# A second attention layer and its expert choice, moved in pieces between the slots of one long gather

## The chip, the cores and the metric

One NeuronCore of one Trainium2 chip runs the whole program. The metric is the device time of one execution in microseconds. Three executions of the kernel before took 2626.95, 2627.26 and 2642.89 us (median 2627.26).

## The reference

Two transformer blocks of depth 2 run one after the other on 256 tokens of width 1024, in float32. The first block (sparse attention, forgetting attention, two MLPs of width 4096) is the same in both kernels and takes the first 1000 us or so; it is left out here. The second block has two layers; each is a mixer, a layer norm, a mixture of very many experts ("PEER"), and a second layer norm:

```python
def second_block(x, c, ...):
    for i in range(2):
        shift, scale, gate = ada_mod(c, ada_w[i, 0], ada_b[i, 0])
        h = x * scale + shift
        f = short_conv_mixer(h, ...) if i == 0 else diff_attention(h, ...)
        x = layer_norm(ALPHA * x + gate * f, ln_g[i, 0], ln_b[i, 0])
        shift, scale, gate = ada_mod(c, ada_w[i, 1], ada_b[i, 1])
        h = x * scale + shift
        f = peer_ffn(h, peer_w_q[i], peer_sub_keys[i], peer_u[i], peer_v[i])
        x = layer_norm(ALPHA * x + gate * f, ln_g[i, 1], ln_b[i, 1])

def peer_ffn(...):                 # for each token, 8 heads
    s = (h @ w_q) . sub_keys       # two halves, 128 scores each
    idx = top 16 of the 16 x 16 sums of the two top-16 lists
    g = softmax(top scores)
    out = sum over 8*16 experts of g * gelu(h . u[idx]) * v[idx]
```

`diff_attention` is causal attention with 8 heads; each head has two softmaxes over 64-wide queries and keys, whose weighted difference multiplies 128-wide values, and the output is normalised per head.

## The kernel before, in words

Tokens are cut in two tiles of 128 (a "token tile" t is 0 or 1). An expert is a row of 2048 floats (u beside v, 8 KB). A **slot** is one (token tile, head, rank): 128 tokens each fetch the expert of that rank, 1 MB by one indirect DMA that POOL issues (`gather`, L437). A layer has 256 slots, the first 128 for token tile 0. The fetched slot lies in one of RING = 8 buffers, and POOL may issue slot s only when slot s - 8 has been used (semaphore `slot_used`). For each slot, in this order: DVE takes the dot product with the token rows (`dot`, L1831), ACT computes gelu, the gated coefficient and a diagonal matrix of it (`gelu`, L1239, L1242, L1243), and PE multiplies the diagonal with the v half into two PSUM banks (`slot`, L830; two matmuls of 128x512 float32, four instructions in the trace). So PE's end of a slot frees its buffer.

DVE also picks the experts: `select_head` for head n + 2 is run in pieces between the dots of head n (its `pump` calls). Once in 16 slots ACT changes its function table from gelu to exp and back (`gate_exp`).

Each engine runs its own program in order, and the stages of the second block follow each other: convolution mixer, layer norm, PEER layer 0 (L825 on PE; the query product `G_PQ` first, the gathers begin near its end), layer norm, attention mixer for both token tiles together (q, k, v tiles `G_QKV`, 16 attention items, output product `G_WO`), layer norm, PEER layer 1, layer norm, output. Products with weights use tiles of 1024 x 512 weights (2 MB, four chunks of 512 KB), loaded by SP into a ring of two (`wring`); a new tile is loaded when the tile two back has been used (`lin_done`). Each product is a sum of three fast terms: ACT rounds the weights to a high part (`split_hi`, L1003), DVE or POOL takes the low part (`split_lo`, L1403, L424), and PE runs three matmuls of 256 columns (L471 to L473). During the attention mixer no gather is under way.

Of the kernel before, what the change touches and what calls it, by code (L numbers as in the profile page):

```python
# [19 lines left out]
F32 = mybir.dt.float32  # L20
# [34 lines left out]
STEPS = 2 * PEER_HEADS  # L55
# [14 lines left out]
G_PQ = [55, 67]  # L70
N_TILES = 71


CHUNK_FREE = {G_KI: (1, 2, 4, 4), G_KV: (1, 2, 4, 4)}
CHUNK_FREE.update({g: (2, 2, 4, 4) for g in (G_BV, G_BV + 1, G_QKV + 4, G_QKV + 5)})
# [33 lines left out]
def build(nc, xT_in, w_stream, wf_in, ada_w, tab_in, vec_in, alibi_in, subkeys, experts, lam_in, subln_in, out):  # L109
    ctx = ExitStack()  # L110
    with ctx:
# [18 lines left out]
        wfh = sb("wfh", [P, KC, HEADS], F32R)  # L130
        whi = sb("whi", [P, CPT, KC, P], F32R)
        at = -(-nc.sbuf_base // 32) * 32
        hT = sb("hT", [P, KC, T])
        hTl = twin("hTl", [P, KC, T], at)
        hTh = sb("hTh", [P, KC, T], F32R)
        tab = sb("tab", [P, N_TAB])
# [95 lines left out]
        pqT = peer(2, 2, SEQ)  # L232
        hrow = peer(2, D)
# [36 lines left out]
        m = carve(3 * KC * SEQ)  # L270
        dq = m(KC, SEQ)
        dk = m(KC, SEQ)
        dv = m(2, D)
        hf = carve(3 * KC * SEQ)(KC, SEQ)
        assert m.at[0] <= RINGN
        m = carve(RINGN)
        d_sm = m(4, SEQ)
        d_p = m(4, SEQ)
        d_a0 = m(2, SEQ)
        d_a = m(2, SEQ)  # L280
        d_at = m(2, 2 * P)
# [5 lines left out]
        d_o = m(2, D)  # L287
        d_o2 = m(2, D)
# [9 lines left out]
        sublns = m(P)  # L298

        xa2 = hT[:, :, 0:SEQ]  # L300
# [5 lines left out]
        def vcol(name, i=0, n=1):  # L306
# [4 lines left out]
        causal = table("causal")  # L311
        x2 = xT[:, :, N_META:T]
# [30 lines left out]
        mod_ready, xa_ready = sem("mod_ready"), sem("xa_ready")  # L343
# [11 lines left out]
        d_qk, d_v, d_s, d_smd, d_nm, d_exp, d_ad, d_ptd, d_ptc, d_pvd, d_oc, d_sqd, d_ssd, d_rtd, d_on = (  # L355
            sem("d_qk"), sem("d_v"), sem("d_s"), sem("d_smd"), sem("d_nm"), sem("d_exp"), sem("d_ad"), sem("d_ptd"),
# [28 lines left out]
        items_d = [(r, h) for r in range(2) for h in range(A_HEADS)]  # L385
# [7 lines left out]
        def _(sp):  # L393
# [12 lines left out]
            sp.wait_ge(ln_done, 4 * KC)  # L406
            sp.dma_start(out, x2).then_inc(out_done, 16)
            sp.wait_ge(out_done, 16)
# [3 lines left out]
        def _(pool):  # L412
# [13 lines left out]
            for layer in range(2):  # L426
                g0 = G_PQ[layer]

                def gather(s):

                    n, r = s // PK, s % RING
                    turn = (2 * SLOTS * layer + s) // RING
                    if s % PK == 0:
                        pool.wait_ge(idx_ready, STEPS * layer + n + 1)
                    if turn:
                        pool.wait_ge(slot_used[r], turn)
                    pool.indirect_dma_start(  # L437
                        g_ring[:, r], None, experts[layer],
                        bass.IndirectOffsetOnAxis(idx[:, s // SLOTS, s % SLOTS:s % SLOTS + 1], 0)).then_inc(g_landed[r], 16)

                for c in range(CPT):
                    split_lo(g0 + 1, c)
                pool.wait_ge(hrow_done, 4 * layer + 4)
                for s in range(RING):
                    gather(s)
                    if s % 2:
                        split_lo(g0 + 2, s // 2)
                for c in range(CPT):
                    split_lo(g0 + 3, c)
                for s in range(RING, 2 * SLOTS):  # L450
                    gather(s)
# [3 lines left out]
        def _(pe):  # L455
# [354 lines left out]
            def layer_norm(i):  # L810
# [4 lines left out]
                for kc in range(KC):  # L815
                    pe.wait_ge(xn_ready, (0, 16, 24, 40)[i] + kc + 1)
# [7 lines left out]
            def peer_layer(layer):  # L824
                def slot(s):  # L825

                    t, r = s // SLOTS, s % RING
                    pe.wait_ge(diag_ready, 2 * SLOTS * layer + s + 1)
                    for b in range(2):
                        last = mm(banks[2 * t + b][:, :], diag[:, r], g_ring[:, r, D + b * TILE_N:D + (b + 1) * TILE_N],  # L830
                                  start=s % SLOTS == 0, stop=s % SLOTS == SLOTS - 1)
                    last.then_inc(slot_used[r], 1)

                def turn_f(t):

                    for c in range(KC):
                        if c % 4 == 0:
                            pe.wait_ge(f_copied, 4 * layer + 2 * t + c // 4 + 1)
                        last = nc.tensor.transpose(banks[4 + 2 * t + c // 4][:, (c % 4) * P:(c % 4 + 1) * P],
                                                   frow[:, c * P:(c + 1) * P], ident)  # L840
                        if c % 4 == 3:
                            last.then_inc(ft_done, 1)
# [3 lines left out]
                for h in range(PEER_HEADS + 1):  # L846
                    if h < PEER_HEADS:

                        for c in (2 * h, 2 * h + 1):
                            g = G_PQ[layer] + c // CPT  # L850
                            if c >= 4:
                                pe.wait_ge(pq_copied, 16 * layer + c - 3)
# [1251 lines left out]
```

## Time and profile before

| what | value |
|---|---|
| time of the profiled execution | 2643.78 us |
| its span, first to last instruction | 2641.8 us |
| median of three timed executions | 2627.26 us |
| PE busy | 2226.3 us (84%) |
| DVE busy | 1677.9 us (64%) |
| ACT busy | 1113.8 us (42%) |
| POOL busy | 649.1 us (25%) |
| DMA, chain that ended last: gathers | 34% |
| DMA packets moved | 742.66 MB, of them the gathers' queue 587.24 MB |
| PE clock granted, mean | 0.925 |

Times are us from the start of the span unless the text says otherwise. Engines: PE is TensorE, DVE VectorE, ACT ScalarE, POOL GpSimd, SP the queue that issues weight loads. A matmul's end is modelled in the profile, so a busy PE is not PE at its peak. The clock is a share of full speed (2.4 GHz).

### The profile page before, as it was taken

What the parts mean: (1) busy time and instruction counts of PE and PEld (TensorE: products, weight loads), DVE (VectorE), ACT (ScalarE), POOL (GpSimd) and SP (SyncE); (2) the same over time, 40 slices, a digit from 0 to 9 for tenths busy, and PEclk for the clock granted to TensorE, in tenths of its full rate; (3) what the DMA queues carried; (4) which work ended last, traced back from release to release, by engine and by line L of the source; (5) the groups of instructions that cost most, each with busy time, mean ns of one, the idle gap of its engine ahead of it and who ended that gap; (6) DMA issues with size and microseconds to landing.
All of it is one profiled execution on the core that took longest, in us unless ns stands there. A gap on an engine that the chain in (4) does not pass through costs nothing.

```text
span 2641.8 us, 30239 instructions
## 1 busy us (share of the span) xinstructions
PE 2226.3 (84%) x10668; PEld 1465.6 (55%) x10668; DVE 1677.9 (64%) x3715; ACT 1113.8 (42%) x2737; POOL 649.1 (25%) x636
## 2 busy tenths in 40 slices
PE   7678999999999998887787877789688887787786
PEld 7546999876999997522222222277683222222222
DVE  4774667554676666577676666456665766666655
ACT  4343543532453433444444444345344444444443
POOL 0000000000001003444444444300054444344341
PEclk8768999985899988999999999987899999999999
DMA  5223577532557644899999999933258999999995
GB/s 202 78 88 125 172 246 246 184 136 80 179 187 286 236 150 152 315 421 422 421 421 421 421 422 419 401 92 105 66 207 353 421 422 421 422 421 421 422 421 220
DMA packets 130924, 742.66 MB, mean 281 GB/s; under 512 B 14432, under 2 KB 16224, under 8 KB 64992
## 3 DMA queue, kind: packets, MB, share of 16 engines
q0 software_dynamic: 87552, 587.24, 54.5%
q1 hardware_dynamic: 42512, 152.12, 17.5%
q8 instruction: 78, 1.28, 0.2%
q10 hardware_dynamic: 720, 1.51, 0.2%
q14 instruction: 62, 0.51, 0.1%
HBM read 739.76 MB, written 1.05 MB: 280 GB/s over the span
## 4 chain that ended last, share of the span: by engine, by line
PE 46%; DMA 34%; DVE 10%; ACT 5%; issue 3%; POOL 2%; SPq 0%; DVEq 0%; POOLq 0%; ACTq 0%
DMA arena<-experts,arena 34%; PE bank L471 10%; PE bank L473 10%; PE bank L472 10%; PE bank L830 7%; DVE arena L1831 3%; PE bank L586 2%; POOL arena L437 1%; ACT arena L1243 1%; PE bank L573 1%; PE bank L615 1%; ACT arena L1242 1%; PE bank L552 1%; ACT whi L1003 1%; POOL wlo L424 1%
## 5 line engine op out<-in xcount | busy, mean ns | idle before, releaser
L830 PE MATMUL bank<-arena 128*128 128x512 f32 x2048 | 1015.3, 628 | 265.2 <-ACT arena L1243 265.1
L1831 DVE CUSTOM_DVE_ANT_0 arena<-arena 128x1024 f32<-128x1024 f32 x512 | 627.0, 1225 | 444.9 <-DMA arena<-experts,arena 444.7
L830 PEld LDWEIGHTS bank<-arena 128*128 128x128 f32 x2048 | 364.2, 194 | 909.5 <-ACT arena L1243 609.1
L437 POOL DMA_INDIRECT arena<-experts,arena x512 | 541.0, 1057 | 757.5 <-PE bank L830 704.9
L471 PE MATMUL bank<-hTh,whi 128*128 128x256 f32 (+1 forms) x1472 | 439.2, 298 | 52.7 <-DVE hTl L1412 42.6
L1403 DVE TENSOR_TENSOR wlo<-wring,whi 128x1024 fp32r<-128x1024 f32 x260 | 316.4, 1224 | 244.5 <-ACT whi L1003 243.8
L472 PE MATMUL bank<-hTl,whi 128*128 128x256 f32 (+1 forms) x1472 | 430.5, 292 | 0.0
L473 PE MATMUL bank<-hTh,wlo 128*128 128x256 f32 (+1 forms) x1472 | 430.1, 292 | 0.0
L1003 ACT CAST whi<-wring 128x1024 fp32r<-128x1024 f32 x284 | 295.9, 1047 | 239.7 <-PE bank L473 238.3
L1239 ACT ACTIVATE arena<-arena 128x1 f32<-128x1 f32 x512 | 103.6, 202 | 673.4 <-DVE arena L1831 672.5
L471 PEld LDWEIGHTS bank<-hTh,whi 128*128 128x128 f32 x1472 | 291.3, 198 | 66.7 <-issue 51.3
L472 PEld LDWEIGHTS bank<-hTl,whi 128*128 128x128 f32 x1472 | 291.6, 198 | 1.2 <-issue 1.0
L473 PEld LDWEIGHTS bank<-hTh,wlo 128*128 128x128 f32 x1472 | 291.9, 198 | 0.0
L1243 ACT ACTIVATE arena<-tab,arena 128x128 f32<-128x128 f32 x512 | 205.4, 401 | 16.7
L419 POOL DMA_DIRECT2D alibi<-ada_w x64 | 33.8, 529 | 574.8 <-DVE arena L1457 553.2
L1242 ACT ACTIVATE arena<-arena 128x1 f32<-128x1 f32 x512 | 150.8, 295 | 16.8
L424 POOL TENSOR_TENSOR wlo<-wring,whi 128x1024 fp32r<-128x1024 f32 x24 | 56.9, 2389 | 371.0 <-ACT whi L1003 370.9
L471 PE MATMUL bank<-h1h,whi 128*128 128x272 f32 (+1 forms) x512 | 147.0, 287 | 0.0
L472 PE MATMUL bank<-h1l,whi 128*128 128x272 f32 (+1 forms) x512 | 146.9, 287 | 0.0
L473 PE MATMUL bank<-h1h,wlo 128*128 128x272 f32 (+1 forms) x512 | 146.5, 286 | 0.0
L473 PEld LDWEIGHTS bank<-h1h,wlo 128*128 128x128 f32 x512 | 97.8, 191 | 0.0
L472 PEld LDWEIGHTS bank<-h1l,whi 128*128 128x128 f32 x512 | 97.6, 191 | 0.0
(253 smaller groups left out, 2473.2 us busy)
## 6 DMA issues: line engine op xcount, KB each, us to landing
wring<-w_stream SPq DMA_DIRECT2D x284, 512.0 KB, 3.6
alibi<-ada_w POOLq DMA_DIRECT2D x64, 512.0 KB, 4.9
arena<-ada_w POOLq DMA_DIRECT2D x32, 512.0 KB, 4.7
arena<-experts,arena POOLq DMA_INDIRECT x512, 15.3
xT<-xT_in SPq DMA_DIRECT2D x1, 1088.0 KB, 5.1
alibi<-alibi_in ACTq DMA_DIRECT2D x1, 1024.0 KB, 6.0
outT<-xT SPq DMA_DIRECT2D x1, 1024.0 KB, 4.6
tab<-tab_in SPq DMA_DIRECT2D x1, 831.0 KB, 6.6
```

The source lines that it names most:

```text
L424: nc.gpsimd.tensor_tensor(wlo[:, g % 2, c], wring[:, g % 2, c], whi[:, c].bitcast(F32), ALU.subtract).then_inc(lo_done, 1)
L437: pool.indirect_dma_start(g_ring[:, r], None, experts[layer], bass.IndirectOffsetOnAxis(idx[:, s // SLOTS, s % SLOTS:s % SLOTS + 1], 0)).t ...
L471: mm(dst, a[0], b[0], start=start, stop=False)
L472: mm(dst, a[0], b[1], start=False, stop=False)
L473: return mm(dst, a[1], b[0], start=False, stop=stop)
L830: last = mm(banks[2 * t + b][:, :], diag[:, r], g_ring[:, r, D + b * TILE_N:D + (b + 1) * TILE_N], start=s % SLOTS == 0, stop=s % SLOTS == ...
L1003: nc.scalar.copy(whi[:, c], wring[:, g % 2, c]).then_inc(hi_done, 1)
L1239: link(af(gel8[:, r:r + 1], act8[:, r:r + 1], ACT.Gelu))
L1242: link(af(coef8[:, r:r + 1], gel8[:, r:r + 1], ACT.Copy, scale=gate[:, s // SLOTS, s % SLOTS:s % SLOTS + 1]))
L1243: af(diag[:, r], ident, ACT.Copy, scale=coef8[:, r:r + 1]).then_inc(diag_ready, 1)
L1403: v.tensor_tensor(wlo[:, g % 2, c], wring[:, g % 2, c], whi[:, c].bitcast(F32), ALU.subtract).then_inc(lo_done, 1)
L1831: v.tensor_tensor_reduce(g_ring[:, r, 0:D], g_ring[:, r, 0:D], hrow[:, t], 1.0, 0.0, ALU.mult, ALU.add, act8[:, r:r + 1]).then_inc(dot_don ...
```

## The change

The gathers of both PEER layers become one sequence of N_SLOTS = 512 slots. Everything that stood between the two layers (layer norm, attention mixer, layer norm, the query product and sub-key scores of layer 1) is done per token tile, as a list of 56 parts. The parts for token tile 0 are spread over slots 128 to 255 (they are begun at slots 131 to 222), those for tile 1 over slots 256 to 383. The final layer norm of tile 0 is 6 parts in slots 384 to 511; that of tile 1 follows the last slot. PE, ACT and DVE each have a generator `mixer_parts(t)`; ahead of its own work for slot s each engine runs the parts that are due at s, the same part numbers at the same slot number on all three.

Inside a part, weight products are plain float32 (`half_tile`: token rows as the stationary operand, 512 weight columns moving, 8 matmuls for a weight tile), without high and low parts. All 12 weight tiles of mixer and query product are loaded twice, once for each token tile. Queries, keys and expert queries come out as rows and are turned by PE transposes (`turn_row`). The layer norm of a tile is a row of small steps on PE, DVE and ACT (`norm_parts`).

```diff
+PARTS_MIXER, PARTS_LAST = 56, 6
...
+def parts_due(s):
+    n = (0, PARTS_MIXER, PARTS_MIXER, PARTS_LAST)[s // SLOTS]
+    return max(0, min(n, (s % SLOTS - 3) * n // 92 + 1))
...
@@ SP @@
-            for g in range(N_TILES):
+            for g in range(N_LOADS):
...
-                    sp.dma_start(wring[:, g % 2, c], w_stream[g, c]).then_inc(w_landed[g % 2][c], 16)
+                    sp.dma_start(wring[:, g % 2, c], w_stream[g if g < N_TILES else g - BESIDE, c]).then_inc(w_landed[g % 2][c], 16)
...
@@ PE @@
+            def norm_parts(q):
+                pe.wait_ge(f_copied, 2 * q + 2)
+                turn_8(4, lambda c: frow[:, c * P:(c + 1) * P], ft_done)
+                yield
+                yield
+                pe.wait_ge(res2_done, q + 1)
+                for kc in range(KC):
+                    last = mm(banks[6][:, 0:P], table("ones_mean"), xnt[:, kc], start=kc == 0, stop=kc == KC - 1)
+                last.then_inc(mean2_done, 1)
+                yield
+                pe.wait_ge(sq3_done, q + 1)
+                for kc in range(KC):
+                    last = mm(banks[7][:, 0:P], table("ones_mean"), sqt[:, kc], start=kc == 0, stop=kc == KC - 1)
+                last.then_inc(var2_done, 1)
+                yield
+                yield
...
+            def half_tile(g, half, dst, lhs):
+                if half == 0:
+                    for c in range(CPT):
+                        pe.wait_ge(w_landed[g % 2][c], 16 * (g // 2 + 1))
+                for kc in range(4 * half, 4 * half + 4):
+                    last = mm(dst, lhs[:, kc], wring[:, g % 2, :, kc], start=kc == 0, stop=kc == KC - 1)
+                if half:
+                    last.then_inc(lin_done, CPT)
...
+            def mixer_parts(t):
+                g0 = G_QKV + BESIDE * t
+                yield
+                yield from norm_parts(2 * t)
+                for x in range(6):
+                    if 1 <= x <= 4:
+                        turn_row(10 * t + x, x - 1)
+                    if x >= 2:
+                        pe.wait_ge(row_copied, 10 * t + x - 1)
+                    half_tile(g0 + x, 0, banks[6 + x % 2][:, :], hfT)
+                    yield
+                    half_tile(g0 + x, 1, banks[6 + x % 2][:, :], hfT)
+                    yield
...
+                for h in range(A_HEADS + 3):
+                    if h < A_HEADS:
+                        for p in range(2):
+                            k = 2 * (A_HEADS * t + h) + p
+                            if h:
+                                pe.wait_ge(d_smd, k - 1)
+                            g = slice(64 * p, 64 * p + 64)
+                            mm(banks[4 + p][:, 0:w], dq[g, h], dk[g, h, 0:w], start=True, stop=True).then_inc(d_s, 1)
+                    if 2 <= h < A_HEADS + 2:
+                        n = A_HEADS * t + h - 2
+                        pe.wait_ge(d_ad, n + 1)
+                        if h >= 4:
+                            pe.wait_ge(d_ptc, n - 1)
+                        for kt in range(t + 1):
+                            last = nc.tensor.transpose(banks[6 + n % 2][:, kt * P:(kt + 1) * P],
+                                                       d_a[:, n % 2, kt * P:(kt + 1) * P], ident)
...
+            for s in range(early, N_SLOTS):
+                for _ in range(parts_begun(s)):
+                    next(beside[s // SLOTS])
+                slot(s)
@@ ACT @@
+            def copy_row(g, n, dst):
+                act.wait_ge(lin_done, CPT * (g + 1))
+                nc.scalar.copy(dst, banks[6 + n % 2][:, :]).then_inc(row_copied, 1)
...
+                for h in range(A_HEADS + 3):
+                    if h < A_HEADS:
+                        for p in range(2):
+                            k = 2 * (A_HEADS * t + h) + p
+                            act.wait_ge(d_nm, k + 1)
+                            if h >= 2:
+                                act.wait_ge(d_ad, A_HEADS * t + h - 1)
+                            af(d_sm[:, k % 4, 0:w], d_sm[:, k % 4, 0:w], ACT.Exp, bias=d_nmx[:, k:k + 1],
+                               accum_out=d_sum[:, k:k + 1]).then_inc(d_exp, 1)
+                    if 2 <= h < A_HEADS + 2:
+                        n = A_HEADS * t + h - 2
+                        act.wait_ge(d_ptd, n + 1)
+                        if h >= 4:
+                            act.wait_ge(d_pvd, n - 1)
+                        nc.scalar.copy(d_at[n % 2][:, 0:w], banks[6 + n % 2][:, 0:w]).then_inc(d_ptc, 1)
+                    yield
...
+            for s in range(early, N_SLOTS):
+                for _ in range(parts_begun(s)):
+                    next(beside[s // SLOTS])
+                gelu(s)
@@ DVE @@
+            def norm_parts(q):
+                i, t = norm_of[q]
+                tile = slice(t * P, (t + 1) * P)
+                if q:
+                    dve.wait_ge(ln2_done, q)
+                link(v.tensor_scalar(xnt[:, :, :], x2[:, :, tile], ALPHA, None, ALU.mult))
+                yield
+                for c in range(KC):
+                    dve.wait_ge(ft_done, 2 * q + c // 4 + 1)
+                    last = v.scalar_tensor_tensor(xnt[:, c], banks[4 + c // 4][:, (c % 4) * P:(c % 4 + 1) * P],
+                                                  adaM[:, i, 16 + c:17 + c], xnt[:, c], ALU.mult, ALU.add)
+                last.then_inc(res2_done, 1)
+                yield
+                dve.wait_ge(mean2_done, q + 1)
+                v.tensor_tensor(xnt[:, :, :], xnt[:, :, :], banks[6][:, 0:P].unsqueeze(1).to_broadcast([P, KC, P]), ALU.subtract).then_inc(xc2_done, 1)
+                yield
+                yield
+                dve.wait_ge(rt3_done, q + 1)
+                dve.wait_ge(sq3_done, q + 1)
+                link(v.reciprocal(rinv[:, 0, 0:P], rt[:, 0, 0:P]))
+                v.tensor_tensor(xnt[:, :, :], xnt[:, :, :], rinv[:, 0, 0:P].unsqueeze(1).to_broadcast([P, KC, P]), ALU.mult).then_inc(xs_done, 1)
+                if i < 3:
+                    dve.wait_ge(xs_done, q + 1)
+                    for c in range(KC):
+                        last = v.tensor_scalar(hfT[:, c], xnt[:, c], both_g[:, i - 1, c:c + 1], both_b[:, i - 1, c:c + 1], ALU.mult,
+                                               ALU.add)
+                    last.then_inc(mod2_ready, 1)
+                yield
...
+                for h in range(A_HEADS + 3):
+                    n = A_HEADS * t + h
+                    if h < A_HEADS:
+                        for p in range(2):
+                            k = 2 * n + p
+                            dve.wait_ge(d_s, k + 1)
+                            if k >= 4:
+                                dve.wait_ge(d_ad, n - 1)
+                            v.tensor_tensor_reduce(d_sm[:, k % 4, 0:w], banks[4 + p][:, 0:w], alibi[:, h, SEQ - w:SEQ],
+                                                   HD ** -0.5, -3.0e38, ALU.add, ALU.max, d_mx[:, k:k + 1]).then_inc(d_smd, 1)
+                        dve.wait_ge(d_smd, 2 * n + 2)
+                        v.tensor_scalar(d_nmx[:, 2 * n:2 * n + 2], d_mx[:, 2 * n:2 * n + 2], -1.0, None, ALU.mult).then_inc(d_nm, 2)
...
+            def tick():
+                s = done[0]
...
+                for _ in range(parts_begun(s)):
+                    next(beside[s // SLOTS])
+                dot(s)
```

Left out of the diff: the buffers that are placed over old ones (keys and values over the weights' high parts, and so on), the attention's end (copies of the output rows, a square, a per-head root, two scalings, eight transposes), the query product (4 tiles, each two half tiles, a `turn_row` and a sub-key product of four matmuls), and two small steps for lambda and the modulation constants. PEER layer 0 up to slot 127 is as before, without four low-part subtractions and one scaling on DVE.

## Rows read from the trace of the kernel before

**Rows 1.** Page, GB/s moved by DMA in 40 equal slices of the span.

```profile
GB/s 202 78 88 125 172 246 246 184 136 80 179 187 286 236 150 152 315 421 422 421 421 421 421 422 419 401 92 105 66 207 353 421 422 421 422 421 421 422 421 220
```

**Rows 2.** Busy time by stretch: length, busy us and instructions per engine, clock, DMA, GB/s.

```profile
1407.00:1725.00 318.00, 250.40 (x515) 88.75 (x513) 198.11 (x464) 134.03 (x407) 124.30 (x119) 0.99 0.98 406
1725.00:1939.00 214.00, 175.66 (x1185) 158.42 (x1186) 127.26 (x353) 95.61 (x204) 9.56 (x4) 0.83 0.30 96
1939.00:2618.00 679.00, 543.56 (x1305) 217.04 (x1304) 438.30 (x1069) 290.38 (x857) 287.82 (x264) 0.97 0.96 397
2618.00:2642.00 24.00, 8.59 (x40) 6.75 (x40) 14.09 (x41) 5.50 (x13) 0.00 (x0) 0.82 0.13 44
...
1815.00:1870.00 55.00, 36.77 (x171) 25.02 (x169) 41.02 (x173) 30.48 (x96) 0.00 (x0) 0.65 0.07 25
```

**Rows 3.** Chain that ended last: start, length, what; two gathers of one buffer.

```profile
1391.00 15.31 DMA arena<-experts,arena
...
1410.88 15.35 DMA arena<-experts,arena
```

**Rows 4.** Line L437 (gather), issue to landing.

```profile
DMA to landing us min/median/max: 5.6/15.3/16.9
```

**Rows 5.** Chain again: ten slots of PE with nothing to wait for.

```profile
1996.01 17.45 PE bank L830 x40
```

**Rows 6.** Groups by line, PE: count, busy us, mean ns, idle before.

```profile
L865 PE MATMUL bank<-arena 128*128 128x128 f32 x120 | 15.8, 274 | 0.0
...
L839 PE MATMUL bank<-tab,arena 128*128 128x128 f32 x32 | 4.4, 279 | 1.4 <-ACT arena L1257 1.4
```

**Rows 7.** Groups by line, DVE, from 1720 to 2642.

```profile
L1831 DVE CUSTOM_DVE_ANT_0 arena<-arena 128x1024 f32<-128x1024 f32 x257 | 314.8, 1225 | 224.9 <-DMA arena<-experts,arena 224.8
...
L1970 DVE TENSOR_TENSOR arena<-arena 128x1024 f32<-128x1024 f32 x2 | 2.5, 1226 | 0.1
```

**Rows 8.** Timeline after a table change: start, length, engine, line, operation, idle before.

```profile
2384.47 1.28 ACT L1239 ACT_TABLE_LOAD   x1
...
2385.76 0.20 ACT L1239 ACTIVATE arena<-arena 128x1 f32<-128x1 f32 x1
...
2386.78 10.55 PE L830 MATMUL bank<-arena 128*128 128x512 f32 x20 [2.01 <-ACT arena L1243]
```

**Rows 9.** Timeline at the end of layer 0's last slot.

```profile
1722.98 1.98 PE L830 MATMUL bank<-arena 128*128 128x512 f32 x4 [0.48 <-ACT arena L1243]
...
1725.00 1.07 ACT L1257 COPY arena<-bank 128x512 f32<-128x512 f32 x2 [2.07 <-PE bank L830]
```

**Rows 10.** Timeline of attention items of token tile 0.

```profile
1819.86 0.72 PE L937 MATMUL bank<-arena 64*128 64x128 f32 x8 [2.73 <-ACT arena L1337]
1820.60 0.28 DVE L1945 CUSTOM_DVE_ANT_0 arena<-bank,alibi 128x128 f32<-128x128 f32 x1
...
1821.11 0.40 ACT L1348 ACTIVATE arena<-arena 128x128 f32<-128x128 f32 x1 [1.40 <-DVE arena L1948]
...
1823.55 0.40 ACT L1348 ACTIVATE arena<-arena 128x128 f32<-128x128 f32 x1 [0.75 <-DVE arena L1948]
...
1824.40 0.24 ACT L1357 COPY arena<-bank 128x128 f32<-128x128 f32 x1
```

**Rows 11.** Timeline of attention items of token tile 1.

```profile
1834.63 0.51 ACT L1348 ACTIVATE arena<-arena 128x256 f32<-128x256 f32 x1 [1.27 <-DVE arena L1948]
...
1835.73 0.24 ACT L1357 COPY arena<-bank 128x128 f32<-128x128 f32 x1
...
1842.95 1.23 PE L937 MATMUL bank<-arena 64*128 64x256 f32 x4
...
1844.21 0.42 DVE L1945 CUSTOM_DVE_ANT_0 arena<-bank,alibi 128x256 f32<-128x256 f32 x1 [1.37 <-PE bank L937]
```

**Rows 12.** Timeline at the per-head root of the attention output.

```profile
1858.28 2.34 DVE L1966 TENSOR_REDUCE arena<-arena 128x8 f32<-128x1024 f32 x2 [3.76 <-ACT arena L1365]
1859.21 1.28 ACT L1368 ACT_TABLE_LOAD   x1
```

More of the change, by code:

```diff
@@ L298, in build @@
         sublns = m(P)
-        xa2 = hT[:, :, 0:SEQ]
+        both_g, both_b = m(2, KC), m(2, KC)
         def table(name):
@@ new lines, in slot @@
+            def slot(s):
+                t, r = s // SLOTS % 2, s % RING
+                pe.wait_ge(diag_ready, s + 1)
+                if s % SLOTS == 0 and s >= 2 * SLOTS:
+                    pe.wait_ge(sc_copied, 8 * (s // SLOTS))
+                for b in range(2):
+                    last = mm(banks[2 * t + b][:, :], diag[:, r], g_ring[:, r, D + b * TILE_N:D + (b + 1) * TILE_N],
+                              start=s % SLOTS == 0, stop=s % SLOTS == SLOTS - 1)
+                last.then_inc(slot_used[r], 1)
@@ L890, in _, with last_parts @@
+            def last_parts(t):
+                yield
+                yield from norm_parts(4 + t)
             h2 = parts(hTh, hTl, 0, SEQ)
@@ L987, in _ @@
+            beside = [None, mixer_parts(0), mixer_parts(1), last_parts(0)]
+            for s in range(early, N_SLOTS):
+                for _ in range(parts_begun(s)):
+                    next(beside[s // SLOTS])
+                slot(s)
+            for _ in last_parts(1):
+                pass
         @block.scalar
@@ new lines, in gate_exp, with copy_rows @@
+            def gate_exp(n):
+                act.wait_ge(ts_shift, n + 1)
+                af(gexp[:, n % 2], ts_[:, n // PEER_HEADS % 2, n % PEER_HEADS], ACT.Exp, bias=gmax[:, n % 2:n % 2 + 1],
+                   accum_out=gsum[:, n % 2:n % 2 + 1]).then_inc(ts_exp, 1)
+            def copy_rows(b, q):
+                if q:
+                    act.wait_ge(ft_done, 2 * q)
+                nc.scalar.copy(frow[:, b * TILE_N:(b + 1) * TILE_N], banks[frow_bank[q] + b][:, :]).then_inc(f_copied, 1)
@@ new lines, in _ @@
+            gate_exp(1)
+            act.wait_ge(sk_done, PEER_HEADS)
+            act.dma_start(skT, subkeys[1]).then_inc(sk_landed, 16)
+            beside = [None, mixer_parts(0), mixer_parts(1), last_parts(0)]
+            for s in range(early, N_SLOTS):
+                for _ in range(parts_begun(s)):
+                    next(beside[s // SLOTS])
+                gelu(s)
+                if s % PK == 2 and PK < s < (TURNS - 1) * PK:
+                    gate_exp(s // PK + 1)
+                if s == LAM_AT:
+                    act.wait_ge(lam_sum, 1)
+                    af(lexp, lsum, ACT.Exp).then_inc(lam_exp, 1)
@@ L1382, in _ @@
+            for _ in last_parts(1):
+                pass
         @block.vector
@@ L1879, in _, with wait_only @@
+            def wait_only():
+                pass
             for n in range(KC + 2):
@@ L1982, in _chunked @@
+            for _ in last_parts(1):
+                pass
 def _chunked(a):
```

792 lines of the change are left out of this document (389 added, 403 removed).

## The prediction, on record before the changed kernel ran

> **What bounds the kernel now.** I read the DMA rate first, then the busy time by stretch, then the chain that ended last, then single lines and the timeline. The rate [rows 1] shows two plateaus at 421 GB/s with a valley of about four slices between them. The plateaus are the two gathers, the valley is the attention mixer. By stretch [rows 2] the valley is 214 us (1725 to 1939) at 96 GB/s, and the gathers run at 406 and 397 GB/s with PE's clock at 0.97 to 0.99. In the chain one buffer starts a gather at 1391.00 and the next at 1410.88 [rows 3], 19.88 us for eight slots, so **2.484 us a slot**, which is 1 MB at 421 GB/s. Of each round 15.3 us are the transfer and its queue, 4.6 us are dot, gelu and PE. A gather alone can land in 5.6 us [rows 4], so in the plateaus the queue is deep: DMA is the bound, and about 10 us of delay in the engines costs nothing before the queue runs dry. The engines have room, if each can work ahead: PE needs 17.45 us for ten slots with nothing to wait for [rows 5], 0.436 us an instruction and **1.745 us a slot**.
>
> **What goes.** The 214 us of valley, and the ramp of the second gather: 679 us for 256 slots [rows 2] against 256 x 2.484 = 636, so 43 us. The tail of 24 us works on half the columns but in coarser steps; I put it at 22. Together 259 us.
>
> **What comes, on DMA.** 24 weight tiles of 2.1 MB at 421 GB/s are 24 x 4.98 = 120 us; two of these are loaded within the gather of layer 0 already. If DMA stayed the bound, the 128 slots with a mixer would take 318 + 60 = 378 us. The sum is then 1407 (end of slot 127: 1725 - 318 [rows 2]) + 2 x 378 + 318 + 22 = 2503 us of span, 139 less than 2641.8. So the question is whether the engines let DMA run in those two stretches. They break even where the stretches take (2641.8 - 1747) / 2 = **447 us each**.
>
> **What comes, on PE.** For one token tile: 12 weight tiles x 16 instructions x 0.436 = 83.7 us (a half tile moves 512 columns like a slot). 128-column instructions cost 15.8 / 120 = 0.132 us, transposes 4.4 / 32 = 0.1375 us [rows 6]: two norms (8 transposes and 32 instructions each) 10.6 us, 48 other transposes 6.6, sub-keys 32 instructions 4.2. That is 105 us without attention. The parts are begun over 92 slots, 1.643 slots a part; 92 slots are 160.5 us of PE. Work alone would be near 280 us there against 288 of DMA (92 x 2.484 + 60): balanced, with no reserve for waits.
>
> **What comes, as waits: the step that decides.** Every engine runs the part ahead of its own work for that slot. Where DVE or ACT wait for PE in the part of slot s, PE has done slot s - 1 and next wants the diagonal of s, which DVE and ACT can only make after their part. Work ahead is impossible at such a slot, and PE stands still for the length of their part, and for dot and gelu.
>
> Prices. From the start of gelu to the start of PE is 1.02 us, and a table load is 1.28 us with the activation right behind it [rows 8]. From the end of PE's work (1722.98 + 1.745) to ACT's start is 0.27 us, a copy of 128x512 is 0.55 (1.07 for two) [rows 9]. A dot is 1.31 with its read, an elementwise pass of 128x1024 1.23 [rows 7].
> - An **ACT copy that waits for PE** costs PE 0.27 + 0.55 + 1.02 = 1.84 us. There are 6 for q, k, v, 2 for the output product, 8 in the query product and 1 last score copy: 17 x 1.84 = 31.3 us; two double copies (expert rows, turned output) at 2.36 each, 4.7.
> - A **norm**: at the mean, 0.27 + subtract 1.25 + dot 1.3 + 1.02 = 3.9; at the variance, 0.27 + root 0.4 + reload gelu 1.28 + 1.02 = 2.95; at the scaling, ACT's eight passes make it late by about 1.5. Two norms 16.7 us.
> - The end of attention (square, sum, root with two loads, two scalings): three parts, about 1.8 each, 5.4. The exp of `gate_exp`, 3.1 us on ACT every 16 slots, no longer hidden behind spare PE time: 6 times about 1, 6.
> - Together 64 us.
>
> **Attention**, eight heads, one part each. From one slot's start on PE: slot 1.745; scores to DVE 0.74 (1819.86 to 1820.60); two reductions and the negation to exp 0.82 (0.51 in the rows for one, and 0.31 for the second); exps to copy 0.85 and copy 0.24 [rows 10]; gelu's table 1.28; 1.02. Sum 6.7 to 6.8, and 0.643 slots without a part at 1.745: 7.95 us a head, 63.6 for eight. For tile 1 scores take 1.26, reductions 0.28 more, exps to copy 1.10, copy 0.12 more [rows 11]: 9.1 a head, 73. Exp's own table load is hidden: a load doesn't stand behind the wait, since ACT's began at 1859.21 while the sum it needed (2.34 for two, from 1858.28) ended near 1859.45 [rows 12]. Three parts after the heads: 13. So 77 and 86 us for 18 slots, where DMA needs 45: more than half of the loss.
>
> **Sum.** Inside a stretch: 74 slots x 1.745 = 129.1, PE 105, waits 64, attention 77 and 86: 375 and 384 us. The other 36 slots are DMA-bound again, 89.4 us, less the 10 us that the full ring gives: 454 and 464. PE's clock: 0 if it stays at the gather's 0.97; in the old attention stage it was 0.65 [rows 2], which is half more on PE's 95 us of work in both attention stretches (36 slots and 32 us of its own), up to 47 us. I take 10, since half of that time PE is full and the gather's rows are nearer. Span: 1747 + 454 + 464 + 10 = **2675**, 33 us over 2641.8. The profiled execution (2643.78) is 16.5 us over the median; I carry the difference: 2627.3 + 33 = **2660 us**. Hidden at no cost: slots 384 to 511 with six parts 15 slots apart, each wait under 4 us and the ring good for 10; DVE (0.6 us a slot for the choice, 1.9 in all with the dot) and POOL (0.94 us an issue); the dropped splits, which lay beside DMA. The bounds on waits: nothing, if engines could run ahead (2503, above), and about 25% more, since latencies between engines were taken from the shortest rows: +50.
>
> The Trainium skill ("ScalarE: Activation LUTs", What ACT_TABLE_LOAD costs) puts a change of table set at about 2.66 us, load and drain, not 1.28. Here 1.28 us lie between load and activation and no drain is seen [rows 8]; an estimate by that page would add 1.38 us at some 24 exposed reloads, 33 us.
>
> **Rivals.**
> - **Not slower but faster: the ring absorbs the waits.** DMA has 8 buffers; if waits come while DMA has a backlog (weights take their share exactly in the product parts), they overlap with transfers. For it: by work alone the stretches balance (280 against 288), and the waits of 1.84 us fall between half tiles. Against it: the ring holds 10 us once, and the stretch is over by more than that already after q, k, v (six times a tile of 7.0, 3.3 slots of 1.745, four transposes and a wait of 1.84, 15.1 us, make 91 us where DMA needs 79). It decides below 447 us a stretch; with attention heads at ACT's own work (1.643 x 0.9 + 1.0 + 0.24 + 2.57 = 5.3 us) and half of the other waits hidden (64 of 128) the span is 2675 - 49 - 64 = 2562, so 2547 us; at most DMA alone, 2503, so 2488. The page "Perfetto Trace Analysis" of the Trainium skill (Optimization Strategy) says that regimes with different most-contended engines may gain from being interleaved; that is this rival's side, and [rows 1] show two such regimes.
> - **PE's clock falls in attention**, and small latencies add up: 37 us more for the clock's upper bound and 20 of latencies: 2717 us. For it: idle of 4 us in each head. Against: bursts of 1 to 2 slots between.
> - **No change that can be told**: waits a fifth smaller than priced, 2627 us.
> - **The gather isn't unbroken**: choosing head 0 of layer 1 begins at slot 224 on DVE, and the last scores are copied at slot 222. If they were late POOL would stand still; but slot 256 is issued at about 248, 14 slots after the choice is done. Under 3%, and it would end near 2700.
>
> **Numbers.** About 1% is what a measurement of this kernel can tell from no change. Forecast (waits as priced, 2635 to 2690) 0.45; ring absorbs 0.27; a fifth smaller 0.12; clock and latencies, with the last rival, 0.16. The lowest quarter of the forecast lies within 1%, so faster 0.27, same 0.25, slower 0.48. The range leaves out the far half of the faster rival and the far end of the clock's: 2560 to 2730; the forecast's own is 2635 to 2690.
>
> **What would show it.** GB/s in the slices of slots 128 to 383 well below 421 (by my sum about 50 MB of weights and 268 MB of experts in 919 us, 347), and back at 421 after slot 384; PE waiting for ACT's diagonal 2 to 4 us at a part; heads 8 and 9 us apart; no stretch with less than 50 GB/s up to the end. The steps fail if heads follow each other in 5 us, if the stretches take under 447 us, or if PE's clock there is below 0.9. A last slot before 2560 would mean that engines do run ahead.

## The result, and the profile after

The changed kernel took 2697.2 us (median of four runs, 2694.18 to 2703.53), the kernel before 2635.07 us beside it (four runs, 2626.95 to 2649.46). The ratio is **1.0233, interval 1.0175 to 1.0291**: 62 us slower. The whole interval lies above 1, so that it is slower is clear; whether by more than 2% is not. The forecast was slower, by 33 us, 2660 us in all. Its direction came true and so did most of its mechanism, and the loss is nearly twice as large: 2697 lies within the range of 2560 to 2730, but above the forecast's own 2635 to 2690.

The page of the changed kernel, in 40 equal slices (PE's granted clock in tenths, the DMA engines' busy share, and what they moved):

```profile
PEclk9758999978899989999999879999997999999998
DMA  5223576544467536999998859799894987999995
GB/s 212 63 86 133 172 260 225 174 140 160 151 238 281 187 107 259 378 422 421 422 421 329 335 205 368 300 365 422 348 356 159 363 313 289 422 421 421 421 422 234
```

The valley of [rows 1] at 96 GB/s is gone. In its place stand thirteen slices with ups and downs, most between 289 and 368 GB/s, one at 422, and the two low ones, attention, at 205 and 159; then 421 up to the last slice. That is the picture that was forecast (347 GB/s on average; 333 and 323 came, below). The same by stretch (columns: stretch and its length in us; busy time and count of PE, PE's weight loads, DVE, ACT, POOL; PE's granted clock; DMA's share; GB/s). The first two stretches are slots 131 to 258 and 259 to 386, each from one slot's diagonal to another's, and the third is slots 387 to 511:

```profile
1395.80:1873.40 477.60, 374.13 (x920) 164.08 (x920) 245.19 (x668) 193.94 (x530) 137.38 (x129) 0.93 0.86 333
1873.40:2353.30 479.90, 374.29 (x944) 165.45 (x944) 248.81 (x668) 196.56 (x531) 136.25 (x128) 0.94 0.84 323
...
2353.30:2668.00 314.70, 250.48 (x540) 94.31 (x540) 202.12 (x470) 140.42 (x418) 126.32 (x119) 0.98 0.99 412
```

The forecast gave these two stretches 454 and 464 us, and 10 for the clock over both: 928. They took **957.5**, 30 more, and these 30 are most of the 37 us by which 2697 misses 2660. From slot 131 to the end of the span the forecast had 1260.5 us, and 1296.5 were measured: besides the 30, some 4 us in slots 387 to 511 (2.52 us a slot instead of 2.484) and 2 where the tail was counted from. What comes before slot 131 took 19 us less in this execution than the forecast carried over. Of these, 13 lie ahead of the first diagonal, which ACT starts at 1064.57 here and at 1077.47 in the profiled execution of the kernel before. After slot 386 DMA is the bound again. No engine is full in the two stretches: PE 78%, DVE 51%, ACT 41%, DMA 86 and 84% by its own column. So waits set the pace. Who waits (engine, line, what for; us in all, times, the longest), from 1380 to 2400 us:

```profile
POOL arena L468 <- PE bank L863: 702.2, 252, 8.6
...
PE bank L863 <- ACT arena L1326: 221.7, 151, 4.5
...
ACT arena L1365 <- PE bank L898: 139.7, 16, 11.6
DVE arena L2008 <- PE bank L938: 131.3, 16, 27.6
...
ACT arena L1397 <- DVE arena L2011: 70.4, 16, 5.3
```

PE stands 222 us for ACT's diagonal of the next slot, while ACT stands 140 us for PE's product (L1365) and DVE 131 us for PE's scores (L2008): engines that wait for each other, at different times. POOL is only late because PE hasn't read the buffers. One head of the attention (start, length, engine, line, operation; idle before it and its releaser):

```profile
1567.14 0.49 PE L938 MATMUL bank<-dk,oT 64*128 64x128 f32 x4
...
1567.66 0.29 DVE L2008 CUSTOM_DVE_ANT_0 arena<-bank,alibi 128x128 f32<-128x128 f32 x1 [5.01 <-PE bank L938]
...
1568.48 0.40 ACT L1397 ACTIVATE arena<-arena 128x128 f32<-128x128 f32 x1 [4.99 <-DVE arena L2011]
...
1569.27 0.24 ACT L1404 COPY tab<-bank 128x128 f32<-128x128 f32 x1
1569.53 1.28 ACT L1321 ACT_TABLE_LOAD   x1
...
1570.82 0.20 ACT L1321 ACTIVATE arena<-arena 128x1 f32<-128x1 f32 x1
...
1571.84 2.82 PE L863 MATMUL bank<-arena 128*128 128x512 f32 x4 [3.72 <-ACT arena L1326]
...
1574.59 0.80 PE L938 MATMUL bank<-dk,oT 64*128 64x128 f32 x4
```

From the exp (1568.48) to PE's start at the next slot (1571.84) are **3.36 us**; the prediction's steps give 3.39 (0.85 + 0.24 + 1.28 + 1.02). The chain is as forecast, link for link. The miss is in the last two rows: the four instructions of the slot take 2.75 us until the next scores (1571.84 to 1574.59), where 1.745 was put in, and these scores take 0.80, where the scores of the head before (1567.14) took 0.49. PE had stood still for 3.72 us ahead of them. Not every head is like this one: the distances from head to head lie between 7.4 and 11.7 us. PE's granted clock in the heads' stretches is 0.73 (token tile 0, below) and 0.79 (tile 1):

```profile
1527.00:1596.40 69.40, 42.99 (x92) 18.06 (x92) 29.39 (x111) 35.83 (x86) 11.23 (x12) 0.73 0.54 196
```

Here are all pieces of a stretch, measured from one slot's diagonal to another's, beside the forecast's steps. The first number is the stretch with token tile 0, the second that with tile 1. The columns on the right belong to the experiments.

| piece (slots) | by the prediction | changed kernel | warm2 | lag1 | lag2 |
|---|---|---|---|---|---|
| first norm (10) | 31 | 37.1 / 35.1 | 33.8 / 33.8 | 27.8 / 28.0 | 27.8 / 27.7 |
| q, k, v (20) | 91 | 90.0 / 91.8 | 89.6 / 89.8 | 82.1 / 82.3 | 73.9 / 73.6 |
| attention (18) | 77 / 86 | 88.4 / 93.3 | 76.2 / 80.3 | 60.2 / 66.6 | 58.0 / 62.2 |
| its end (7) | 21 | 20.5 | 20.5 | 18.8 | 17.2 |
| output product (6) | 28 | 28.5 | 28.5 | 14.7 | 13.8 |
| second norm (8) | 28 | 33.6 / 32.3 | 31.0 / 29.3 | 29.2 | 29.1 |
| turning the expert rows (2) | 7 | 5.5 / 5.6 | 5.3 | 6.9 | 6.3 / 6.7 |
| query product (21) | 87.5 | 90.3 / 90.3 | 90.3 | 69.9 | 66.8 |
| the other 36 slots | 79.4 | 83.8 / 82.6 | 82.3 / 82.0 | 88.6 / 84.0 | 94.6 / 86.0 |
| stretch | 454 / 464, and 10 for the clock over both | 477.7 / 479.9 | 457.5 / 459.7 | 398.2 / 400.4 | 387.5 / 383.2 |

(The pieces by the prediction are without its 6 us a stretch for the exp of `gate_exp`, which fall into several pieces of the measured columns. With them they add up to 456 and 465, 1 to 2 us over the stretch by rounding.)

### The profile page after: what moved, and what is told of

It reads as the page before. It is cut to its first block, busy times and chain, and to the rows that moved or that the text cites. A ratio compares the mean times of both kernels' runs of the same rounds, so it can differ in the third digit from the quotient of the medians.

```text
span 2692.3 us, 29009 instructions
## 1 busy us (share of the span) xinstructions
PE 2245.2 (83%) x10076; PEld 1415.3 (53%) x10076; DVE 1599.2 (59%) x3619; ACT 1125.2 (42%) x2748; POOL 623.3 (23%) x624
## 3 DMA queue, kind: packets, MB, share of 16 engines
q8 instruction: 74, 1.21, 0.2%
## 4 chain that ended last, share of the span: by engine, by line
PE 58%; DMA 20%; ACT 10%; DVE 9%; issue 3%; POOL 1%; SPq 0%; ACTq 0%; DVEq 0%; POOLq 0%
DMA arena<-experts,arena 19%; PE bank L863 18%; PE bank L502 8%; PE bank L504 8%; PE bank L503 8%; PE bank L898 6%; DVE arena L2051 2%; ACT arena L1326 2%; ACT L1321 2%; ACT arena L1325 1%; PE bank L604 1%; PE bank L617 1%; PE bank L646 1%; ACT arena L1321 1%; PE bank L583 1%
## 5 line engine op out<-in xcount | busy, mean ns | idle before, releaser
L863 PE MATMUL bank<-arena 128*128 128x512 f32 x2048 | 1033.3, 642 | 342.3 <-ACT arena L1326 342.3
L1547 DVE TENSOR_TENSOR wlo<-wring,whi 128x1024 fp32r<-128x1024 f32 x224 | 272.9, 1224 | 195.4 <-ACT whi L1086 194.6
L502 PE MATMUL bank<-hTh,whi 128*128 128x256 f32 (+1 forms) x1152 | 339.5, 295 | 30.9 <-DVE hTl L1556 25.3
L504 PE MATMUL bank<-hTh,wlo 128*128 128x256 f32 (+1 forms) x1152 | 334.0, 290 | 0.0
L503 PE MATMUL bank<-hTl,whi 128*128 128x256 f32 (+1 forms) x1152 | 334.0, 290 | 0.0
L1086 ACT CAST whi<-wring 128x1024 fp32r<-128x1024 f32 x236 | 245.8, 1046 | 205.7 <-PE bank L504 204.2
L502 PEld LDWEIGHTS bank<-hTh,whi 128*128 128x128 f32 x1152 | 224.2, 195 | 40.1 <-issue 30.5
L504 PEld LDWEIGHTS bank<-hTh,wlo 128*128 128x128 f32 x1152 | 224.7, 195 | 0.0
L503 PEld LDWEIGHTS bank<-hTl,whi 128*128 128x128 f32 x1152 | 224.3, 195 | 0.6 <-issue 0.5
L454 POOL DMA_DIRECT2D alibi<-ada_w x64 | 33.8, 529 | 569.4 <-DVE arena L1601 547.7
L898 PE MATMUL bank<-wring,hfT 128*128 128x512 f32 x320 | 144.0, 593 | 0.0
```

Of the source, the lines that this page charges most:

```text
L502: mm(dst, a[0], b[0], start=start, stop=False)
L503: mm(dst, a[0], b[1], start=False, stop=False)
L504: return mm(dst, a[1], b[0], start=False, stop=stop)
L898: last = mm(dst, lhs[:, kc], wring[:, g % 2, :, kc], start=kc == 0, stop=kc == KC - 1)
L1086: nc.scalar.copy(whi[:, c], wring[:, g % 2, c]).then_inc(hi_done, 1)
L1547: v.tensor_tensor(wlo[:, g % 2, c], wring[:, g % 2, c], whi[:, c].bitcast(F32), ALU.subtract).then_inc(lo_done, 1)
```

## Experiments

Each ratio is against the kernel before, run beside it on the same chip.

**1. One slot late, and two.** ACT and DVE take their part of slot s only with slot s + 1 (or s + 2). PE and SP stay as they are. On ACT (on DVE the same, from slot 1 on):

```diff
-                for _ in range(parts_begun(s)):
-                    next(beside[s // SLOTS])
+                at = s - 1            # lag2: s - 2
+                for _ in range(parts_begun(at)):
+                    next(beside[at // SLOTS])
```

> ACT and DVE run the part of slot s one slot later than PE (ahead of their own work for slot s + 1), so at a part that waits for PE the diagonal of slot s is ready. Theory 1 (PE stands still at each such part for the other engines' part, dot and gelu, and its clock falls in the pauses): each of the about 35 waiting parts of a token tile gets one slot of PE work, 1.7 us, as cover; 60 us less per stretch, PE clock in the attention window from 0.77 towards 0.9, a head about 8 us, total 2530 to 2570 us. Rival 2 (the repeated weight loads make DMA the bound of the stretches): no change, 2697. Rival 3 (PE's own work for plain float32 products is the bound): no change, 2697.

> As before with two slots: theory 1: waits longer than one slot (the heads, the norms) get a second one as cover, 10 to 25 us less per stretch than with one slot, down to what DMA needs (378 us a stretch): 2490 to 2540 us in all. Rivals 2 and 3: no change, 2697.

Measured: lag1 2540.06 us, 0.9631 (0.9588 to 0.9673); lag2 2514.38 us, 0.9508 (0.9457 to 0.9559). The same instructions, 157 and 183 us less than in the changed kernel. One slot late saves 79 us a stretch, where 60 were expected. The first two stretches of lag2, and one of its heads:

```profile
1407.40:1794.90 387.50, 347.42 (x920) 153.91 (x920) 245.83 (x668) 195.29 (x530) 140.98 (x129) 0.98 1.00 411
1794.90:2178.10 383.20, 345.49 (x944) 155.25 (x944) 249.48 (x668) 197.58 (x530) 142.98 (x128) 1.00 0.99 404
```

```profile
1539.36 0.49 PE L938 MATMUL bank<-dk,oT 64*128 64x128 f32 x4
...
1541.19 1.98 PE L863 MATMUL bank<-arena 128*128 128x512 f32 x4 [0.86 <-ACT arena L1326]
...
1543.11 0.49 PE L938 MATMUL bank<-dk,oT 64*128 64x128 f32 x4
```

DMA is back at 404 to 411 GB/s, and between two heads PE stands 0.86 us instead of 3.72. PE has slot s in hand while ACT and DVE still work on what it gave them before. The granted clock rises too, from 0.93 and 0.94 to 0.98 and 1.00, so these savings contain what the clock gives back; experiments 3 and 4 show what the clock is worth by itself. So **the order in which ACT and DVE take the parts is the cause of the loss**: not the work, and not the mixing of gather and mixer as such. "The ring absorbs the waits" was wrong for the changed kernel and right for this order: the 2503 us of span that the prediction gave for DMA alone are 16 under lag2's 2518.7.

**2. Little data.** The weights' second passes load an eighth of their bytes; in the other seven eighths the products of token tile 1 use what lay there before.

```diff
-                    sp.dma_start(wring[:, g % 2, c], w_stream[g if g < N_TILES else g - BESIDE, c]).then_inc(w_landed[g % 2][c], 16)
+                    at = g if g < N_TILES else g - BESIDE
+                    if g < N_TILES:
+                        sp.dma_start(wring[:, g % 2, c], w_stream[at, c]).then_inc(w_landed[g % 2][c], 16)
+                    else:
+                        sp.dma_start(wring[:, g % 2, c, 0], w_stream[at, c][:, 0]).then_inc(w_landed[g % 2][c], 16)
```

> The second load of each of the 12 weight tiles moves an eighth of it (64 KB of each 512 KB), 22 MB less, nearly all of it in slots 256 to 383; the rest of the tile is what lay there. Rival 2: that stretch gets 50 us shorter (480 to 430). Theory 1 and rival 3: under 8 us, as DMA is idle for a sixth of it.

Measured: 2703.87 us in one run. Its second stretch:

```profile
1881.00:2363.40 482.40, 377.92 (x944) 166.80 (x944) 248.77 (x668) 196.62 (x532) 139.28 (x129) 0.93 0.76 285
```

285 GB/s instead of 323, and 482.4 us instead of 479.9: in this one run the bytes of the second loads cost the changed kernel nothing.

**3. Spare matmuls in the heads.** PE gets work without use where it would stand still. The results go to a bank that is written anew anyway.

```diff
+                    if h < 7:
+                        for _ in range(3):
+                            mm(banks[2 * t + 1][:, :], ident, tab[:, 0:TILE_N], start=True, stop=True)
```

> Three matmuls of 128x512 float32 on constants into a bank nobody reads are added on PE at the end of the parts of heads 0 to 6, where PE would stand still for 3.7 us. If the low clock (0.77) is a cost of its own, they keep the clock near 0.95 and a slot at 1.75 us instead of 2.8: 5 to 10 us less per stretch, 2680. If the pauses alone cost and the clock does not matter: no change, 2697. If PE's work is the bound: 14 x 2.6 = 36 us more, 2733.

Measured: 2676.88 us, 1.0146 (1.0100 to 1.0192), **20 us less with more work**. Its heads' stretch, and one head (L957 are the spare matmuls; lines behind them are numbered three higher):

```profile
1536.60:1591.30 54.70, 45.71 (x133) 19.14 (x131) 29.35 (x111) 35.82 (x85) 11.24 (x12) 1.00 0.68 250
```

```profile
1567.51 2.74 PE L957 MATMUL bank<-tab 128*128 128x512 f32 x6
...
1571.39 1.98 PE L863 MATMUL bank<-arena 128*128 128x512 f32 x4 [1.15 <-ACT arena L1329]
...
1573.31 0.49 PE L938 MATMUL bank<-dk,oT 64*128 64x128 f32 x4
```

The pause of 3.72 us is 1.15, filled by six instructions; the clock goes from 0.73 to 1.00, and the next slot lasts 1.92 us up to its scores instead of 2.75. The heads follow each other in **7.81 and 8.56 us** on average instead of 9.91 and 10.42. Forecast were 7.95 and 9.1: at the full clock the prices of the heads were right, and a little high for tile 1.

**4. The same at the norms' waits.** Two more spare matmuls behind the mean's and behind the variance's.

```diff
+                for _ in range(2):
+                    mm(banks[7][:, :], ident, tab[:, 0:TILE_N], start=True, stop=True)   # banks[6] at the variance
```

> The kernel with the three spare matmuls in heads 0 to 6, and two more after the mean and after the variance of each norm. If the norms' 35 to 37 us (31 by the sum) come from the clock, 0.86 in the first of them, they fall to 31 to 33 each and the time to 2660 to 2670. If not, the spare work adds up to 8 x 3.5 us in pauses of 3 to 4 us: no gain over 2677.

Measured: 2658.11 us, 1.0079 (1.0053 to 1.0104). All spare matmuls together save 39 us (the ratio falls by 0.0154, 41 us by that). The two stretches take 457.5 + 459.7 = **917.2 us**; the forecast without its term for the clock was 454 + 464 = 918. With the clock kept up, the sum holds to the microsecond. That it fits so closely is luck, since pieces are off both ways: the two norms together 6 and 4 over, the query product 3 over twice, attention 1 and 6 under.

**5. ACT alone late, DVE alone late.** One half of the edit of lag1 each.

> Only ACT runs its parts one slot late; DVE stays at PE's slot. By theory 1 the copies on ACT that wait for PE (about 21 a token tile) are covered, 36 us less per stretch, 2615 to 2640 us; the heads gain little, since DVE still takes its reductions and then the dot of slot s after PE's scores (0.7 + 0.6 + 0.9 + 1.3 + 1.0 us, as long as ACT's way was): 9 us a head or more. If the heads are held by ACT's table loads alone they fall to 7 us and the time to 2590.

> Only DVE runs its parts one slot late. By theory 1 nearly nothing is won, since ACT still stands between PE's part and the diagonal of the same slot in every waiting part: 2680 to 2700 us, heads 10 us. If DVE's order were the cause (dot behind its part) it would win as much as both engines late, 2540.

Measured: lag_act 2660.56 us, 1.0072 (1.0044 to 1.01), above the 2615 to 2640 that was forecast; lag_dve 2693.04 us, 1.0198 (1.0155 to 1.024), within 2680 to 2700. With ACT alone late the copies were covered as expected (q, k, v 79 and 84, output product 14.7, query product 72 us), but the heads went from 9.91 and 10.42 to 10.93 and 11.41, and the second norm from 33 to 38. One head of lag_act:

```profile
1559.44 0.74 PE L938 MATMUL bank<-dk,oT 64*128 64x128 f32 x4
...
1561.76 1.22 DVE L2052 CUSTOM_DVE_ANT_0 arena<-arena 128x1024 f32<-128x1024 f32 x1
...
1563.02 0.20 ACT L1321 ACTIVATE arena<-arena 128x1 f32<-128x1 f32 x1 [7.34 <-DVE arena L2052]
...
1564.03 2.93 PE L863 MATMUL bank<-arena 128*128 128x512 f32 x3 [3.37 <-ACT arena L1326]
```

DVE does its part of the head first and the slot's dot (L2052) only behind it, at 1561.76. ACT, which now wants to make the diagonal ahead of its exps, stands 7.34 us for this dot, and its exps come after it. A slot needs both DVE and ACT ahead of PE; late on one alone, the other keeps PE in step.

**6. No table change.** The exps become plain copies with bias, so that gelu's table needn't be loaded again in the heads.

```diff
-  af(d_sm[:, k % 4, 0:w], d_sm[:, k % 4, 0:w], ACT.Exp, bias=d_nmx[:, k:k + 1],
+  af(d_sm[:, k % 4, 0:w], d_sm[:, k % 4, 0:w], ACT.Identity, bias=d_nmx[:, k:k + 1],
```

> The two exps of each attention head are replaced by Identity with the same operands, so no function table is changed in a head and none is changed back for gelu (the attention weights are then no softmax). Theory 1: the reload of gelu's table, 1.28 us, leaves each of 16 heads' pauses, the load of exp's was hidden: 20 us less, and up to 10 more where the clock holds: 2667 to 2677. If each change costs 2.66 us: 42 us less, 2655. If the heads are not on the path: no change.

Measured: 2692.79 us, 1.0193 (1.0149 to 1.0237). That is 4 us less by the medians and 10 by the ratios, whose intervals overlap, so a gain is not shown; 20 to 30 were expected: missed. Why:

```profile
1565.24 1.22 DVE L2051 CUSTOM_DVE_ANT_0 arena<-arena 128x1024 f32<-128x1024 f32 x1
1565.30 0.24 ACT L1404 COPY rt<-bank 128x128 f32<-128x128 f32 x1
...
1566.51 0.20 ACT L1321 ACTIVATE arena<-arena 128x1 f32<-128x1 f32 x1 [0.96 <-DVE arena L2051]
```

ACT is through with the head at 1565.54 but waits 0.96 us for the dot, which DVE can only begin after its own part. Copy to activation is 1.21 us here and 1.55 in the changed kernel: of the 1.28 us of the load 0.34 was on the path in this head, and 16 times that would be 5 us. The two ways from the scores to the slot's diagonal, over ACT and over DVE, are nearly equally long.

**7. Half the product.** Each weight product does half of its matmuls.

```diff
-                for kc in range(4 * half, 4 * half + 4):
-                    last = mm(dst, lhs[:, kc], wring[:, g % 2, :, kc], start=kc == 0, stop=kc == KC - 1)
+                for kc in range(4 * half, 4 * half + 2):
+                    last = mm(dst, lhs[:, kc], wring[:, g % 2, :, kc], start=kc == 0, stop=kc == 5)
```

> Each half tile of the weight products in the two mixer stretches does 2 of its 4 matmuls (half the sum of each product is left out). Theory 1, PE's work and the waits stand one behind the other: 24 x 1.745 = 42 us less per stretch, 2613, with the waits as they were. Rival 2, DMA as the bound: no change. If PE's work lay partly beside the waits, under 30 us a stretch.

Measured: 2628.32 us, 0.9955 (0.9936 to 0.9975), 69 us less; 33 a stretch, where 42 were expected. Output product and query product gave what they should (6.9 and 13.4 us), q, k, v 12 and 15 instead of 21. There DMA takes over; the stretch of q, k, v of token tile 0:

```profile
1429.80:1507.60 77.80, 59.13 (x137) 24.82 (x136) 28.09 (x76) 27.82 (x79) 19.65 (x20) 0.93 0.99 402
```

77.8 us at 402 GB/s; the prediction had 79 us as DMA's need there. Where DMA leaves room, PE's work lies on the path in its full length.

**8. The parts spread wider.** Over 112 slots instead of 92.

```diff
-    return max(0, min(n, (s % SLOTS - 3) * n // 92 + 1))
+    return max(0, min(n, (s % SLOTS - 3) * n // 112 + 1))
```

> The 56 parts are begun over 112 slots, not 92. Theory 1: the pauses stay as many and as long, but 20 slots of each stretch that took DMA's 2.3 to 2.5 us now pass at PE's 1.745: 10 to 15 us less per stretch, 2667 to 2677; heads 0.6 us further apart. If the density of parts is what chokes the engines, more: under 2650.

Measured: 2657.8 us, 1.0083 (1.005 to 1.0116), 39 us less, more than forecast (2667 to 2677). The heads go at 10.36 and 10.89 us over more slots each; the 20 slots that moved in from the DMA-bound rest cost 1.25 us each in the first stretch and 1.45 in the second, where they had cost about 2.4. Less than their 1.745 us of PE work suggests that they also fill pauses; which ones is open.

**9. Two slots late, and what then bounds.** lag2 with little data, and lag2 with the parts over 108 slots.

> ACT and DVE two slots late, and the second loads cut to an eighth. With the pauses gone theory 1 has DMA as the bound (408 GB/s in both stretches with two slots late): the second stretch falls from 383 us by 25 to 45, which it did not do (480 and 482) where the engines paused. If what is left after two slots is still waiting between engines, it stays within 10 us of 383.

> ACT and DVE two slots late, parts over 108 slots. DMA needs 378 us a stretch and 385 are taken; more even weight loads give back at most that: 2500 to 2514 us. If DMA isn't the bound, 10 us less per stretch as in the kernel with 112 slots: under 2495.

Measured: lag2little 2493.86 us in one run; its second stretch falls by 7.6 us, to 375.6, where 25 to 45 were expected. So DMA isn't alone in bounding lag2. With the load gone DMA moves 364 GB/s and PE is busy for 347 of 378 us (1780 to 2158), and PE still waits 25 us for ACT's diagonal. What is left is then PE's work and short waits between engines, as the expectation's other branch had it (within 10 us of 383); the two are not told apart. lag2x: **2503.68 us, 0.9501 (0.9467 to 0.9534)**, the fastest, 5% under the kernel before and 7% under the changed one (each by its ratio). In its two stretches DMA stands at its bound and PE is busy for 89 and 92%:

```profile
1396.00:1781.70 385.70, 345.12 (x920) 155.76 (x920) 245.92 (x668) 197.01 (x531) 145.81 (x129) 0.98 1.01 412
1781.70:2160.90 379.20, 348.74 (x944) 159.27 (x944) 249.47 (x668) 198.89 (x532) 143.34 (x128) 0.98 1.00 408
```

Its span is 2500.1 us, 3 under the prediction's 2503 for DMA alone. The wider spread itself is not shown to be worth anything: the medians of lag2 and lag2x are 11 us apart, and their runs overlap.

## Why the prediction was right, and where it was off

- **What goes, and DMA's side: right.** The rate is 421 to 422 GB/s in the slices before slot 128 and after 386, as in [rows 1]. 378 us a stretch was DMA's need; lag2 and lag2x come to 379 to 388.
- **No work ahead at a slot with a part: right.** lag1 and lag2 show it, with 157 and 183 us.
- **Copies: right.** q, k, v 90.0 and 91.8 for 91; the output product 28.5 for 28; query product 90.3 for 87.5; end of attention 20.5 for 21; late by a slot, the output product takes 14.7.
- **Heads: prices right, clock missing.** 9.9 and 10.4 us measured for 7.95 and 9.1; with the clock kept at 1.00 it is 7.81 and 8.56. (The seven steps as priced give 6.7, and with 0.643 slots 7.8, so 7.95 was added up 0.1 too high.) The table load took what [rows 8] say: 1.28 us, and the activation right behind it (1569.53 to 1570.82). The drain of about 1.38 us that the Trainium skill ("ScalarE: Activation LUTs", What ACT_TABLE_LOAD costs) adds does not show in this trace.
- **PE's clock: the term that was mis-sized.** The prediction took **10 us** between 0 and 47, since PE is full for half of that time and the gather's rows were nearer. The spare matmuls show about **39 us**; by the pieces some 25 of them lie in attention and 10 in the norms. The pause was seen ("idle of 4 us in each head") and so was the clock of 0.65 in the old attention stage [rows 2], but the bursts of one or two slots between the pauses were counted against a fall. They do not keep the clock up: in the heads it is 0.73 and 0.79. The norms, for which there was no clock term, lost in the same way (37.1 and 33.6 us; 33.8 and 31.0 with spare matmuls). So 29 us are missing from this term, beside the 30 by which the two stretches ran over. The Trainium skill ("TensorE: Matmul & The Clock Gate", HAM oscillation) tells of kernels whose waits between groups of matmuls let the clock fall, so that each group starts cold. By this rule the trace agrees in part: the clock is 0.73 in the heads and 1.00 with the pauses filled, but not every head starts at the lower level (scores of 0.49 us at 1567.14, of 0.80 at 1574.59).
- **Norms: a few us low beyond the clock.** 33.8 us with spare matmuls for 31, 31.0 and 29.3 for 28. The reload after the root, the subtraction and the dot were all priced; which link is longer is open.
- **The other 36 slots: 3 to 4 us low.** 83.8 and 82.6 for 79.4. The ring's gain was put at 10 us; it is about 6.
- **The tail: right.** From the last diagonal to the end it is 24.3 us, and 26.1 in the kernel before: 2 less, as forecast (24 and 22 were counted from the end of the last slot).
- **The rivals.** "The ring absorbs the waits" fell; it needed an order that the change does not have. "The clock falls and latencies add up" (2717 us) came nearer than the forecast itself, 20 us off for 37. Its clock is shown: 39 us, where it had up to 47. Its 20 us of latencies are not in the sum: what the norms, the query product and the other slots were over, other pieces were under. "A break in the gather" fell: no slice of the gather is below 159 GB/s.
- **The signs.** GB/s well below 421 and back after slot 384, PE waiting 2 to 4 us for ACT's diagonal, and both stretches over 447 us all came. Of the signs against the steps one came in part: PE's clock is 0.93 and 0.94 over the stretches, but below 0.9 in the heads, and that is where the sum failed.

## What to carry to other kernels

When dependent work is put between the steps of a stream, don't let all engines do it at the same step: in-order engines then wait for each other in turn. Put it one or two steps later on each engine that stands between the data and the last engine, on all of them and not on one alone, and look in the trace for the bound that comes next. Where PE pauses for some microseconds between short bursts, don't price the next burst at the clock of a stage without such pauses: here the heads had 0.73 and the gather 0.98. And try spare matmuls in the pause.

## What the runs showed of the hardware

- More matmuls made the kernel faster: 3 spare ones in seven of eight heads and 2 at each wait of the norms, 39 us of 2697. In the heads the granted clock rose from 0.73 to 1.00. The levels are 1.2 and 2.4 GHz, so by estimate 0.73 means the lower one for about half of the time.
- Taking the table loads out of the heads gave 4 us, which is within the noise, though each is 1.28 us on ACT and there are 16 reloads of gelu's table on ACT's way, since DVE's way to the same point was only 0.34 us shorter in the head that was read.
- With 411 GB/s for 387 us beside 90% of PE's time (347 of 387), 50% of ACT's and 63% of DVE's, nothing of contention shows in single durations: a slot's four instructions take 1.98 us and a dot 1.22 in lag2, as in [rows 7, 9].
